# Attention with v stationary, weights divided on GpSimd, an earlier GT1 row and another order of the last residual

### Which function is being tuned?

```python
mod = silu(c) @ w_ada + b_ada
sh1, sc1, gt1, sh2, sc2, gt2 = split(mod, 6)
h = rmsnorm(x, g_pre_mix) * (1 + sc1) + sh1
z = h @ w_in                                   # x is 256 tokens x 1024, float32
# latent attention, 8 heads: q, k of 64 + 32 (rotated), v of 64
# chunked attention, 8 heads of 64, with a relative bias
s = q @ k.T * scale (+ bias), masked by chunks of 64
o = softmax(s) @ v
x = x + gt1 * rmsnorm(concat(o_a, o_b) @ w_o, g_post_mix)
h = rmsnorm(x, g_pre_ffn) * (1 + sc2) + sh2
# mixture of experts: top 4 of 32, each w_gu[e] 1024 x 2048, w_down[e] 1024 x 1024, float32
f = sum over chosen e of gate * (((up + 1) * glu) @ w_down[e] + b_down[e])
out = x + gt2 * rmsnorm(f, g_post_ffn)
```

### Which lines change?

In the projections, the GT1 row of `mod` is finished on VectorE ahead of the sums for SH2 instead of behind them. In the attention, the scores are softened in place in one of six buffers instead of in three buffers for scores and three for weights, and TensorE makes scores four groups ahead instead of three. VectorE takes the reciprocal of each group's sums and GpSimd multiplies the weights with it before they are turned. v is then stationary and the turned weights move, so the outputs come out turned, and VectorE copies them once for each of four parts. The turning of the outputs is gone, and the projection runs through without it. GpSimd writes and spreads the rows of `mod` around its new work. At the end, the last unit of the last expert is loaded in two halves, two of the matmuls that only fill the time of TensorE are taken out between the halves of the last product and one behind it, and the last norm is split into halves of 512 columns on ScalarE and VectorE, with one instruction on VectorE for scale and residual.

```diff
@@ -156,11 +157,9 @@
         bias = take([P, HEADS, SEQ])
         rope_t = take([P, 4, HEADS, HALF])
         xn = take([P, TH, D], start=base_q)
-        s_sb = take([P, 3, 512], start=base_w)
-        p_sb = take([P, 3, 512], start=base_w + 1536)
-        pT = take([P, 2, 512], start=base_w + 3072)
+        p_sb = take([P, PB, 512], start=base_w)
+        pT = take([P, 2, 512], start=base_w + 512 * PB)
         assert base_w + 4096 <= base_q
-        o_sb = take([P, TH, D], start=base_q)
         b_gu_f = take([3 * E, 2 * F], start=base_qT)
         oT = hT
...
@@ -222,11 +221,17 @@
         gq_col, gkv_col = small[:, 40:42], small[:, 42:43]
         ssq, rms, rstd = small[:, 44:52], small[:, 52:60], small[:, 60:68]
-        nmax = small[:, 68:80]
+        nmax = small[:, 136:136 + 4 * PB]
         rsum = small[:, 80:112]
-        rrec = small[:, 112:120]
         nb_neg = small[:, 120:122]
         gsum = small[:, 122:124]
+        def sums_of(i):
+            mixer, b, heads = GROUPS[i]
+            first = (2 * mixer + b) * HEADS + heads[0]
+            return rsum[:, first:first + heads[-1] - heads[0] + 1:heads[1] - heads[0]]
         ones = small[:, 128:129]
         spare = small[:, 132:133]
...
@@ -298,6 +303,12 @@
             else:
                 src = dn_v[bass.ds(e, 1), :, 4 * (u - GU_UNITS):4 * (u - GU_UNITS) + 4, :]
             sp.dma_start(weights(m, u), src.rearrange("a p k n -> p (a k) n")).then_inc(arrived[place(m, u)], 16)
+        def load_halves(sp, e, m):
+            src = dn_v[e:e + 1, :, KC // 2:, :].rearrange("a p k n -> p (a k) n")
+            sp.dma_start(weights(m, UNITS - 1)[:, 0:2, :], src[:, 0:2, :]).then_inc(arrived[place(m, UNITS - 1)], 16)
+            sp.dma_start(weights(m, UNITS - 1)[:, 2:4, :], src[:, 2:4, :]).then_inc(L["dn_end"], 16)
         block = ctx.enter_context(nc.Block())
@@ -373,14 +384,17 @@
                     if isinstance(e, int) and e + ahead >= E:
                         break
                     sp.wait_ge(used[u], jobs_done)
-                    load(sp, e + ahead, (m + ahead) % TURN, nu)
+                    if isinstance(e, int) and (e + ahead, nu) == (E - 1, UNITS - 1):
+                        load_halves(sp, E - 1, (m + ahead) % TURN)
+                    else:
+                        load(sp, e + ahead, (m + ahead) % TURN, nu)
             with sp.Fori(0, E // TURN) as turn:
                 for m in range(TURN):
                     follow(turn * TURN + m, m)
             follow(E // TURN * TURN, 0)
             for t in range(TH):
-                sp.wait_ge(S["res_sum" if t == 0 else "res_ok"], 1)
+                sp.wait_ge(S["res_ok"], t + 1)
                 sp.dma_start(out_v[:, t, :], out_sb[:, t, :]).then_inc(S["stored"], 16)
             sp.wait_ge(S["stored"], 16 * TH)
...
@@ -415,18 +429,38 @@
             nc.gpsimd.memset(small[:, 129:130], 0.0).then_inc(S["b3_ok"], 1)
-            for i, v in enumerate(SPREAD):
+            def row_out(i):
                 pool.wait_ge(S["mod_ok"], 3 + i)
-                pool.dma_start(rows_dram[i].rearrange("(g n) -> g n", g=4), mod[0:P:32, v, :]).then_inc(L["rows"], 16)
-            pool.wait_ge(L["rows"], 16 * len(SPREAD))
-            pool.wait_ge(S["oT_ps"], 4)
-            for i, v in enumerate(SPREAD):
-                pool.dma_start(bc[v], rows_dram[i].partition_broadcast(P)).then_inc(L[f"bc{v}"], 16)
+                pool.dma_start(rows_dram[i].rearrange("(g n) -> g n", g=4),
+                               mod[0:P:32, SPREAD[i], :]).then_inc(L["rows"], 16)
+            def row_spread(i):
+                pool.dma_start(bc[SPREAD[i]], rows_dram[i].partition_broadcast(P)).then_inc(L[f"bc{SPREAD[i]}"], 16)
+            row_out(0)
+            row_out(1)
+            for i, (mixer, b, heads) in enumerate(GROUPS):
+                K, n = (b + 1) * P, len(heads)
+                p3 = p_sb[:, i % PB, :].rearrange("p (n k) -> p n k", n=n)
+                pool.wait_ge(S["inv_ok"], i + 1)
+                nc.gpsimd.tensor_tensor(p3, p3, sums_of(i).unsqueeze(2).to_broadcast([P, n, K]),
+                                        ALU.mult).then_inc(S["p_ok"], 1)
+            row_out(2)
+            pool.wait_ge(L["rows"], 48)
+            pool.wait_ge(S["oT_sb"], 4)
+            for i in range(3):
+                row_spread(i)
+            row_out(3)
             pool.dma_start(wr, w_router[0].rearrange("(k p) n -> p k n", p=P)).then_inc(L["wr"], 16)
             pool.dma_start(brt, b_router.partition_broadcast(P)[:, 0, :]).then_inc(L["wr"], 16)
             pool.dma_start(bd, b_down[0]).then_inc(L["bd"], 16)
+            pool.wait_ge(L["rows"], 64)
+            row_spread(3)
             for t in range(TH):
                 for i in range(2):
...
@@ -438,8 +472,6 @@
                     nc.gpsimd.tensor_tensor(h2[:, t, :], h2[:, t, :], hb[:, t, i, :],
                                             ALU.subtract).then_inc(S["hb_sub"], 1)
-            pool.wait_ge(S["res_mul"], 1)
-            nc.gpsimd.tensor_tensor(out_sb[:, 0, :], out_sb[:, 0, :], xs[:, 0, :], ALU.add).then_inc(S["res_sum"], 1)
...
@@ -588,19 +620,14 @@
                     last = mm(ps[:, SC_BANK[i % 3], n * K:(n + 1) * K], l, r, start=True, stop=True)
                 last.then_inc(S["sc_ps"], 1)
-            for i in range(3):
+            for i in range(4):
                 scores(i)
             def transposed(i):
-                pe.wait_ge(S["exp_ok"], i + 1)
+                pe.wait_ge(S["p_ok"], i + 1)
                 if i >= 2:
                     pe.wait_ge(S["pT_act" if i % 2 == 0 else "pT_dve"], i // 2)
-                transposes([(p_sb[:, i % 3, j * P:(j + 1) * P], P) for j in range(4)],
+                transposes([(p_sb[:, i % PB, j * P:(j + 1) * P], P) for j in range(4)],
                            ps[:, 2 + i % 2, :]).then_inc(S["pT_ps"], 1)
-            def outputs_turned(b):
-                transposes([(o_sb[:, t, (2 * b + i) * P:(2 * b + i + 1) * P], P) for i in range(2) for t in range(TH)],
-                           ps[:, b, :]).then_inc(S["oT_ps"], 1)
             def project(t, n, rows):
@@ -611,8 +638,8 @@
             transposed(0)
             for i, (mixer, b, heads) in enumerate(GROUPS):
-                if i + 3 < len(GROUPS):
-                    scores(i + 3)
+                if i + 4 < len(GROUPS):
+                    scores(i + 4)
                 if i + 1 < len(GROUPS):
                     transposed(i + 1)
                 if i in ada_after:
@@ -620,35 +647,25 @@
                     if v == GT2 and rows[0] == 0:
                         pe.wait_ge(S["mod_ok"], 5)
                     ada(v, 7, col, rows)
-                if i == len(GROUPS) - 2:
-                    pe.wait_ge(S["sc_sb"], len(GROUPS))
-                    pe.wait_ge(S["o_ok"], 2)
-                    outputs_turned(0)
-                    outputs_turned(1)
                 part = 2 * mixer + b
                 if part >= 2 and i and GROUPS[i - 1][:2] != (mixer, b):
-                    pe.wait_ge(S["o_ok"], part - 1)
+                    pe.wait_ge(S["oT_sb"], part - 1)
                 pe.wait_ge(S["pT_act" if i % 2 == 0 else "pT_dve"], i // 2 + 1)
                 vals = v_a if mixer == 0 else v_b
                 for n, h in enumerate(heads):
                     for kb in range(b + 1):
                         j = n * (b + 1) + kb
-                        last = mm(ps[:, 4 + part % 2, h * VD:(h + 1) * VD], pT[:, i % 2, j * P:(j + 1) * P],
-                                  vals[:, kb, h * VD:(h + 1) * VD], start=(kb == 0), stop=(kb == b))
+                        last = mm(ps[64 * (h % 2):64 * (h % 2) + 64, 4 + part % 2, (h // 2) * P:(h // 2 + 1) * P],
+                                  vals[:, kb, h * VD:(h + 1) * VD], pT[:, i % 2, j * P:(j + 1) * P],
+                                  start=(kb == 0), stop=(kb == b))
                 last.then_inc(S["pv_ps"], 1)
-            pe.wait_ge(S["oT_act"], 2)
-            pe.wait_ge(S["o_ok"], 3)
+            pe.wait_ge(S["oT_sb"], 3)
             pe.wait_ge(L["wo"], 16)
-            project(0, 0, range(KC // 2))
-            pe.wait_ge(S["o_ok"], 4)
-            outputs_turned(2)
-            outputs_turned(3)
-            project(0, 1, range(KC // 2))
-            pe.wait_ge(S["oT_dve"], 2)
-            project(0, 0, range(KC // 2, KC))
-            project(0, 1, range(KC // 2, KC)).then_inc(S["wo_ps"], 1)
+            project(0, 0, range(KC))
+            pe.wait_ge(S["oT_sb"], 4)
+            project(0, 1, range(KC)).then_inc(S["wo_ps"], 1)
             pe.wait_ge(S["mod_ok"], 6)
             project(1, 0, range(KC))
             project(1, 1, range(KC)).then_inc(S["wo_ps"], 1)
...
@@ -802,10 +819,12 @@
             def down(turn, m, few, ends):
                 for d in range(2):
-                    if ends:
-                        keep_clock(1 + d, TR)
+                    if ends and d == 0:
+                        keep_clock(1, TR)
```

(95 more changed lines are left out.)

### What does the profiler show before the change?

How to read it: one execution, slowest core, us unless ns; L and a number is a source line. 1 busy time by engine, 2 the same in 40 slices (tenths; PEclk the granted TensorE clock), 3 DMA queues, 4 the chain that set the end, 5 groups by cost and what they waited for, 6 DMA issues and landing times.

```text
span 1182.2 us, 17674 instructions
## 1 busy us (share of the span) xinstructions
PE 967.1 (82%) x7002; PEld 397.7 (34%) x7003; DVE 259.0 (22%) x551; ACT 188.8 (16%) x338; POOL 42.7 (4%) x33
## 2 busy tenths in 40 slices
PE   4897998999998666666799987667778699889976
PEld 2574755433333121112233332112222233323322
DVE  1167534312111111111112111111111112112113
ACT  1102524111211111111112111111111111211112
POOL 1070012000000000000000000000000000000000
PEclk9998998799999898887999997888989999989998
DMA  9989557799999999999999999999999993999994
GB/s 349 349 301 363 209 221 291 288 416 367 419 418 418 418 418 418 418 418 418 418 419 418 418 418 417 417 418 417 419 418 417 417 417 124 419 418 419 418 416 198
DMA packets 83955, 448.51 MB, mean 379 GB/s; under 512 B 4340, under 2 KB 6460, under 8 KB 51068
## 3 DMA queue, kind: packets, MB, share of 16 engines
q1 hardware_dynamic: 82684, 445.77, 93.2%
q0 software_dynamic: 832, 2.39, 0.6%
q10 hardware_dynamic: 416, 0.00, 0.0%
HBM read 447.09 MB, written 1.06 MB: 379 GB/s over the span
## 4 chain that ended last, share of the span: by engine, by line
SPq 45%; PE 35%; DMA 11%; DVE 4%; issue 3%; ACT 1%; POOL 0%; DVEq 0%; ACTq 0%; POOLq 0%
SPq L300 43%; DMA mem<-in_w_gu_dram 9%; PE ps L795 8%; PE ps L817 4%; PE ps L773 4%; PE ps L507 2%; PE ps L608 2%; PE ps L813 2%; DMA mem<-in_w_in_dram 2%; PE ps L452 1%; PE ps L520 1%; PE ps L741 1%; PE ps L499 1%; PE ps L636 1%; PE ps L659 1%
## 5 line engine op out<-in xcount | busy, mean ns | idle before, releaser
L773 PE MATMUL ps<-mem 128*32 128x512 f32 x1472 | 212.4, 718 | 104.8 <-DMA mem<-in_w_gu_dram 104.8
L795 PE MATMUL ps<-mem 128*64 128x512 f32 x896 | 201.0, 602 | 23.6 <-DMA mem<-in_w_gu_dram 23.6
L773 PEld LDWEIGHTS ps<-mem 128*32 128x32 f32 x1472 | 45.5, 121 | 247.8 <-DMA mem<-in_w_gu_dram 159.0
L795 PEld LDWEIGHTS ps<-mem 128*64 128x64 f32 x896 | 64.7, 138 | 152.7 <-issue 112.5
L1299 DVE TENSOR_SCALAR mem<-ps 64x512 f32<-64x512 f32 x23 | 15.7, 683 | 453.2 <-PE ps L773 453.2
L1011 ACT ACTIVATE mem<-mem 128x512 f32<-128x512 f32 x37 | 23.3, 630 | 511.7 <-DVE mem L1299 315.0
L817 PE MATMUL ps<-mem 128*64 128x512 f32 x448 | 99.2, 595 | 4.3 <-DVE mem L1313 4.3
L813 PE MATMUL ps<-mem 128*32 128x512 f32 x736 | 86.4, 601 | 14.3 <-DVE mem L1313 9.3
L741 PE MATMUL ps<-mem 64*128 64x512 f32 x296 | 78.0, 647 | 0.0
L1304 DVE TENSOR_SCALAR mem<-ps 128x512 f32<-128x512 f32 x14 | 9.7, 692 | 282.0 <-PE ps L795 282.0
L685 PE MATMUL ps<-mem 128*128 128x64 bf16 x1824 | 67.9, 196 | 0.0
(11 more groups left out here) (208 smaller groups left out, 673.6 us busy)
## 6 DMA issues: line engine op xcount, KB each, us to landing
mem<-in_w_gu_dram SPq DMA_DIRECT2D x128, 2048.0 KB, 25.6
mem<-in_w_down_dram SPq DMA_DIRECT2D x64, 2048.0 KB, 30.6
mem<-in_w_ada_dram SPq DMA_DIRECT2D x11, 2048.0 KB, 16.7
mem<-in_w_in_dram SPq DMA_DIRECT2D x3, 2048.0 KB, 19.1
mem<-in_w_o_dram SPq DMA_DIRECT2D x1, 4096.0 KB, 22.5
mem<-in_w_ada_dram SPq DMA_DIRECT2D x2, 1024.0 KB, 18.7
mem<-rows POOLq DMA_DIRECT2D x4, 512.0 KB, 5.7
mem<-in_w_in_dram SPq DMA_DIRECT2D x1, 1664.0 KB, 20.0
```

The lines of the kernel that those rows point to most:

```text
L773: last = mm(ps[FEW * g:FEW * g + FEW, GATE, :], xgT[:, kk * SLOT:kk * SLOT + FEW], weights(m, u)[:, k, 512 * g:512 * g + 512], start=False ...
L795: last = mm(ps[SLOT * g:SLOT * g + SLOT, GATE + bank, :], xgT[:, kk * SLOT:(kk + 1) * SLOT], weights(m, u)[:, k, bank * F + 512 * g:bank * ...
```

### How fast was the old version?

| what | before |
|---|---|
| time, median of 3 (lowest to highest) | 1182.06 us (1179.1 to 1183.44) |
| the profiled execution | 1184.16 us, span 1182.2 us |
| busy: TensorE, VectorE, ScalarE, GpSimd | 82%, 22%, 16%, 4% |
| DMA over the span | 379 GB/s, 448.51 MB |
| GB/s in slices 4 to 8 of 40 (118 to 266 us, counted from 0: 29.6 us each) | 209, 221, 291, 288, 416 |
| GB/s in slices 9 to 32 | 367 in the first, then 417 to 420 |
| GB/s in slices 33 to 39 | 124, 419, 418, 419, 418, 416, 198 |
| chain that ended last, by engine | queue of SyncE 45%, TensorE 35%, DMA 11%, VectorE 4%, issue 3% |

### What happened to the run time?

The kernel now needs 0.56% more time.

The changed kernel took 1188.37 us (median; 1187.84 to 1189.0) and the kernel before, run beside it, 1182.06 us (1179.1 to 1183.44). That is 6.3 us slower by the medians; the ratio over all runs is 1.0056, with a 95% interval of 1.004 to 1.0072. The profiled execution's span went from 1182.2 to 1186.6 us.

A forecast was written before the change was run, and what follows sets the result against it. From about 217 us the experts' weights, streamed by DMA, were taken to set the pace. The terms 3.3 + 2.4 + 2.0 - 1.3 + 1.8 gave 8.2 us saved, so 1174 us, between 1168.5 and 1179.5.

The forecast's parts named there:

- should come off the end whole: Before the expert loop: whatever shortens the way to the projection was to shorten the whole run by as much.
- The GT1 row: Before the k and v product: with the row first, VectorE becomes the limit; gain 3.3 us.
- Attention: Scores to projection: TensorE nearly full, so its own work counts; product with v, turning and a later start were estimated.
- the product with v: In attention: weight loads of 64 columns instead of 128 save 0.2 us a group, 2.4 us in all.
- the turning at the end: End of attention: 12 instructions turning outputs, 1.48 us, go; four are a group's own, so 1.0 us gained.
- the later start: First attention group: GpSimd's product, reciprocal and hand-overs delay it by 2.4 us, a net loss of 1.3 us.
- the fourth scores: First attention group: scores made one group further ahead fill 1.1 us of the 2.4 us delay.
- The projection: Projection after attention: the second set of turning outputs, 8 instructions in 1.04 us, goes.
- GpSimd: In attention: its product on 512 columns takes 1.1 us, half of the 2.12 us seen for 1024.
- the feared 13 us: Attention's strongest adverse case: GpSimd slows VectorE, reciprocals queue, each of 12 groups waits 1.1 us; time about 1187 us.
- The tail: After the loop: 1.99 us of filling matmuls go, VectorE's chain stays about as long; 1.8 us counted.

### Why was the prediction wrong?

The forecast was 1174 us, 8 us faster than before; the kernel took 1188.37 us, 6 us slower than the 1182.06 us before.

**The main cause.** The change shortened TensorE's code ahead of the expert loop by 33 instructions, which moved the loop to a place from which its code is fetched again in every turn. Instruction packets went from 19 to 93, TensorE's unexplained idle time at the starts of jobs from 19.7 to 95.2 us, and the loop from 940.1 to 953.8 us. With 12 tiny matmuls put in ahead of the loop at a time when TensorE was idle (47 instructions), and all of the change kept, it took 1173.12 us with 19 packets, against 1183.66 us for the kernel before beside it. With 56 such matmuls in the kernel before, which moved its loop by 223 instructions (256 less 33), that kernel took 1199.32 us against 1183.23, with 94 packets. With 64 of them, 255 instructions, it took 1183.36 us with 20 packets. So the place of the code cost 15 to 16 us, more than the 10 us that the change brought.

The Trainium skill, "Runtime: NRT & Kernel Launch", section "Instruction fetch mechanics", says that instructions are fetched in 16 KiB blocks of 256 and that TensorE's store holds 128 KiB, 2048 instructions. The packets here agree with the block (1.52 MB in 93 packets is 16.3 KB each), and so does the kernel that behaved as before once its loop was moved by 255. By those figures, as an estimate, a loop of about 1,720 instructions (6.7 blocks) touches seven blocks from some places and eight from others, and eight fill the store; that this is where the fetching begins is not shown by any run here. The same section says that a taken branch to code outside a window of two blocks waits until that code is fetched. The stalls of up to 10.6 us in the changed kernel agree with such a wait; the two blocks don't agree with the kernel before, whose loop of nearly seven blocks ran from 331 to 931 us with no instruction packet.

**The step that failed** is the first: that what shortens the way to the experts "should come off the end whole". It took the loop for a fixed length that only moves. Its start did move, by 6.6 us; its length grew by 13.7, from 940.1 to 953.8 us. The prediction looked at what TensorE executes and not at where its code lies, though a loop of about 1,720 instructions stood in the kernel and the page already had a row for the instruction queue.

**The stalls don't count in full.** Between the changed kernel and the same with its loop put back, TensorE's unexplained idle time differed by 73.3 us and the span by 15.2. Where DMA sets the pace, at 416 to 418 GB/s, a stall only replaces a wait for weights (55.6 us more of these in the faster kernel). Where TensorE sets the pace, as around 990 us, where DMA falls to 124 GB/s in a slice before and to 90 after, a stall moves the end. That the place of a stall decides is read from the waits; no run moved a single stall.

**The GT1 row: the mechanism right.** The forecast said that VectorE would become the limit and give 3.3 us. The scores started 2.65 us earlier, while the stretch itself had begun 0.83 us later, so the row gave about 3.5.

**Attention: wrong in size and place.** From the first scores to the projection the forecast was 2.1 us less (2.4 for the product with v, 1.0 for the turning at the end, less 1.3 for the later start). The stage took 41.25 us before and 41.39 after. The product with v went from 1.10 to 0.66 us in groups 2 to 6, but not in the last six (1.09), whose heads all use the same half of the array: there the shorter weight loads bought nothing. Over the stage its busy time fell from 12.7 to 10.8 us. That this is near the 2.4 forecast is luck, since the forecast took 0.2 us from every one of the 12 groups. The busy time of the turning fell from 8.5 to 8.2 us, not by 1.0. That the halves decide is read from these rows; no run changed the order of the heads. The first group's delay of 2.17 us was forecast (2.4), and the fourth scores filled 0.86 us of it where 1.1 was forecast. What was not forecast came behind it: the idle time of 2.81 us was followed by a granted clock of 0.54 from 118.6 to 122.3 us, at which the scores behind it took 1.68 us instead of 1.03, the next turning 1.06 instead of 0.66 and the product 1.12. The idle time and the low clock stand next to each other in the trace; no run tested that one caused the other. The Trainium skill, "TensorEngine Tiling (Array Packing)", section "Key Properties", says that different tiles can load and multiply at the same time; the trace agrees where a group has heads of both halves (0.66 us) and shows none of it where all are in one (1.09 us).

**The projection: right.** Without the turning of the outputs between its parts it took 27.7 us, against 28.6: 0.8 us saved where 1.0 was forecast.

**GpSimd: right.** Its product took 1.04 us a group where 1.1 was forecast. It held TensorE up for 3.2 us in all, 2.8 of it in the first group, so the feared 13 us did not come. Nor did VectorE slow down beside it: its instruction that scales and masks a group's scores took 0.69 us before and after.

**A gain that wasn't forecast.** From the end of the projection to the first job it took 32.3 us before the change and 29.1 after, with the granted clock at 0.73 and 0.82 in most of it. This isn't the change's doing for certain: the kernel before with 20 tiny matmuls at its start, which leave this stage alone, also had 0.82 there and opened its first job 3.0 us earlier.

**The tail: right, a little small.** It was forecast to save 1.8 us and saved 2.8 (21.3 to 18.5).

With the loop at a good place the same change gave 1173.12 us, 10.5 us less than the kernel before beside it where 8.2 was forecast. That is close, but not by the forecast's own terms: attention gave about 2 us less, the stage before the experts about 3 more, and the tail 1 more.

### What carries over to other kernels?

When a kernel has a long loop, look at the instruction queue's row before and after every edit, even one far from the loop: a rise in packets, with idle time of "issue" at the start of jobs, meant here that code was being fetched again. Put some tens of harmless instructions ahead of the loop before judging the edit, since its own worth (here some -10 us) and the code's place (here some +15 us) come out as one number. And where one engine streams at full rate, a stall of another counts only in the stretches where the stream waits for it.

### What did the runs show of the hardware?

- A loop of about 1,720 TensorE instructions ran from 331 to 931 us, nearly seven of its ten turns, with no instruction packet from one place (19 in the whole run), and with 8 to 12 packets in every 100 us of that time from a place 33 instructions earlier (93 in the whole run). A place 255 instructions on was as good as the first (20 packets).
- Fetches under a full stream of weights came with long idle times: the job that opened at 380.52 us stood 8.23 us with two instruction packets in flight around it, and the longest such idle time was 10.6 us.
- An idle time of 2.81 us on TensorE, at 115 to 118 us, was followed by 3.7 us at a mean granted clock of 0.54; in the kernel before, an idle time of 1.50 us at the same place was followed by 1.00.
